# The first weight unit of a one-layer encoder trunk is asked for on ScalarE's DMA queue instead of SyncE's

### What is the reference?

```python
h = _rmsnorm(x, mix_norm[l])
z = h @ w_in[l]
u, v, q, f, i, og, gates = _split_cols(z, IN_SIZES)
a = _gmlp_branch(gelu(u), gelu(v), ...)          # block-causal mixing
b = _hgrn2_branch(q, f, i, og, lower_bounds[l], hg_norm_g[l])   # gated recurrence, state 128x128 per head
y = sigmoid(gate_a) * (a @ w_br_gm[l]) + sigmoid(gate_b) * (b @ w_br_hg[l])
x = x + y @ w_out[l]
x = x + _conv_ffn(_rmsnorm(x, ffn_norm[l]), w_up[l], conv_w[l], conv_b[l], w_down[l])
return _rmsnorm(x, final_norm)
```

### What was edited?

Unit 0 leaves SyncE's list of requests and becomes the first instruction of ScalarE's program, on ScalarE's own DMA queue. It goes to the same buffer and raises the same semaphore. The rest of SyncE's list keeps its order.

```diff
         sp.dma_start(params[:, :], par).then_inc(par_in, 16)
         load_first(0)
-        load_unit(0)
         load_first(1)
         for u in range(1, 5):
             load_unit(u)
...
+        act.dma_start(raw[0][:, :, :], w_units[0]).then_inc(raw_in[0], 16)
         act.wait_ge(consts_made, 2)
         act.activation(lower[:, 1, :], lower[:, 0, :], ACT.Exp).then_inc(exp_made, 1)
```

### Where does the old version spend its time?

One profiled execution on the slowest core, in us unless ns is written; L12 is line 12 of the kernel. 1 busy time (PEld: TensorE's weight loads), 2 busy tenths in 40 slices (PEclk: granted clock), 3 DMA queues, 4 the chain that ended last, 5 costly groups with the idle time before them and its releaser, 6 DMA issues.

```text
span 569.6 us, 10568 instructions; the slowest of 8 cores (568.3 to 569.6 us)
## 1 busy us (share of the span) xinstructions
PE 560.2 (98%) x4300; PEld 539.4 (95%) x4300; DVE 433.2 (76%) x777; ACT 310.9 (55%) x484; POOL 1.7 (0%) x8
## 2 busy tenths in 40 slices
PE   8999999999999999999999999999999999999995
PEld 8999989899998989989999999999999999999994
DVE  3899896786969385936758797889999888876652
ACT  4785647364553314354447553757767666666540
POOL 1000000000000000000000000000000000000000
PEclk9999999999999999999999999999999999999997
DMA  8971214040300004446324664645776666557741
GB/s 252 282 226 48 68 44 112 1 112 22 90 1 2 1 0 130 137 142 185 113 75 127 188 203 151 187 145 152 213 224 195 187 186 185 183 169 227 216 127 74
DMA packets 26912, 76.61 MB, mean 135 GB/s; under 512 B 2288, under 2 KB 9712, under 8 KB 26864
## 3 DMA queue, kind: packets, MB, share of 16 engines
q1 hardware_dynamic: 26864, 75.94, 44.9%
HBM read 74.88 MB, written 1.05 MB: 133 GB/s over the span
## 4 chain that ended last, share of the span: by engine, by line
PE 96%; DMA 2%; DVE 1%; ACT 0%; issue 0%; SPq 0%; DVEq 0%; ACTq 0%
PE bank L1275 23%; PE bank L1268 23%; PE bank L1269 23%; PE bank L1388 5%; PE bank L1389 5%; PE bank L1390 5%; PE bank L1424 2%; DMA raw<-w_units 2%; PE bank L1498 1%; PE bank L1403 1%; PE bank L1482 1%; PE bank L1484 1%; PE bank L1483 1%; PE bank L1361 0%; PE bank L1367 0%; PE bank L1362 0%
## 5 line engine op out<-in xcount | busy, mean ns | idle before, releaser
L763 DVE TENSOR_TENSOR w_lo<-raw,w_hi 128x1024 fp32r<-128x1024 f32 x116 | 141.4, 1221 | 65.0 <-ACT w_hi L445 64.6
L445 ACT ACTIVATE w_hi<-raw 128x1024 fp32r<-128x1024 f32 x116 | 122.5, 1057 | 70.5 <-PE bank L1275 35.0
L1268 PE MATMUL bank<-h_hi,w_hi 128*128 128x258 f32 x528 | 129.6, 283 | 0.0
L1269 PE MATMUL bank<-h_lo,w_hi 128*128 128x258 f32 x528 | 129.3, 282 | 0.0
L1269 PEld LDWEIGHTS bank<-h_lo,w_hi 128*128 128x128 f32 x528 | 99.6, 189 | 0.1
L1268 PEld LDWEIGHTS bank<-h_hi,w_hi 128*128 128x128 f32 x528 | 99.6, 189 | 0.1
L1275 PE MATMUL bank<-h_hi,w_lo 128*128 128x258 f32 x528 | 74.3, 283 | 0.0
L1275 PEld LDWEIGHTS bank<-h_hi,w_lo 128*128 128x128 f32 x528 | 67.9, 189 | 0.0
L1268 PE MATMUL bank<-h_hi,res_hi 128*128 128x256 f32 x248 | 59.0, 281 | 0.0
L1269 PE MATMUL bank<-h_lo,res_hi 128*128 128x256 f32 x248 | 58.1, 277 | 0.0
L1269 PEld LDWEIGHTS bank<-h_lo,res_hi 128*128 128x128 f32 x248 | 46.6, 188 | 0.0
(11 more groups left out here) (285 smaller groups left out, 1037.8 us busy)
## 6 DMA issues: line engine op xcount, KB each, us to landing
raw<-w_units SPq DMA_DIRECT2D x119, 512.0 KB, 3.7
x_in<-x_t SPq DMA_DIRECT2D x7, 1024.0 KB, 8.2
staged<-w_units SPq DMA_DIRECT2D x5, 512.0 KB, 11.8
x_early<-x_t SPq DMA_DIRECT2D x2, 512.0 KB, 8.6
out<-fin SPq DMA_DIRECT2D x4, 256.0 KB, 3.2
masks<-masks_in SPq DMA_DIRECT2D x1, 512.0 KB, 12.5
gm_w<-gm_wt SPq DMA_DIRECT2D x1, 256.0 KB, 14.4
lnb_row<-ln_b SPq DMA_DIRECT2D x1, 256.0 KB, 8.4
```

The costliest lines, as they stand in the source:

```text
L445: act.activation(dst[:, :, :], src[:, :, :], ACT.Copy).then_inc(hi_made, 1)
L763: dve.tensor_tensor(lo[:, :, :], place_of(u)[0][:, :, :], hi[:, :, :].bitcast(F32), ALU.subtract).then_inc(lo_made, 1)
L1268: pe.matmul(dst, hi[:, k, :], rhs_hi(k), start=first and n == 0, stop=False)
L1269: pe.matmul(dst, hi[:, k, :], rhs_lo(k), start=False, stop=False)
```

### How long did it take before?

| what | value |
|---|---|
| time, median of 3 runs | 571.32 us (570.64 to 571.70) |
| the profiled execution's own time | 571.37 us |
| its span, slowest core | 569.6 us (cores 568.3 to 569.6) |
| granted TensorE clock, cores | 0.994 to 0.997 |
| PE busy | 560.2 us, 98% |
| DVE busy | 433.2 us, 76% |
| ACT busy | 310.9 us, 55% |
| DMA, mean over the span | 135 GB/s, 76.61 MB |

### What was predicted before the run?

TensorE was taken to set the time, its first column's start counting almost one for one. Against a possible 0.4 us gain stood a 0.3 to 1.1 us delay; likeliest 571.3 + 0.5 = 571.8 us, range 570.7 to 573.1.

### Faster or slower?

Change in run time: +0.18%.

| | before | changed |
|---|---|---|
| median of 22 executions each | 571.13 us | 572.25 us |
| ratio, 95% interval | 1 | 1.0018 (1.0012 to 1.0024) |
| profiled execution, slowest span | 569.6 us | 570.5 us |
| cores, span | 568.3 to 569.6 us | 567.7 to 570.5 us |
| PE busy | 560.2 us | 560.4 us |

The account below looks back on a forecast made before the run.

Parts of the forecast that it names:

- +0.5 us: Whole kernel: likeliest net change, from TensorE's first column starting later; no change beyond 0.2%, chance 0.68.
- Unit 0 would no longer be waited for: Before ScalarE's cut of unit 0: its 0.4 us idle wait could be given back, TensorE starting at 10.8 us.
- x lands at 9.5 to 10.3 us if the two share evenly: First half of x, sharing DMA engines with unit 0: TensorE starts at 11.5 to 12.3 us, 0.3 to 1.1 later.
- A later start of the first column reaches the end almost one for one: TensorE's first column, started at 11.22 us: any shift reaches the kernel's end nearly in full, since TensorE is almost always busy.
- The slower case: Start of kernel: unit 0 wholly ahead of x, ScalarE's chain 1.6 us later, 572.9 us; slower by over 0.2%: chance 0.25.

### Why was the prediction right in its verdict and partly wrong in its steps?

It said 571.8 us, 570.7 to 573.1, most likely no change beyond 0.2%. Measured were 572.25 us and a ratio of 1.0018 (1.0012 to 1.0024): inside the range, but twice the likeliest +0.5 us, and so close to 0.2% that the interval reaches past it. That it stayed within 0.2% was in part luck. Timed a second time, the changed kernel took 571.92 against 571.20 us, ratio 1.0003 (0.9988 to 1.0017).

In what follows a core is called low when its mean clock over the whole span was 0.993 or less.

- **The main cause, stated outright.** Asked for at once, the 512 KB of unit 0 compete with the parameters and the first half of x. x is seen at a mean of 9.58 instead of 8.02 us and on one core at 11.02 us, so TensorE, whose warm-up ends near 10 us, stands idle before its first column, longest on the cores where x is latest. In the profile two cores, idle for 1.95 and 2.74 us, came back at half clock for some 3.5 us; their first column took 4.46 and 4.20 us instead of 3.65, and they were the slowest two of the eight. The counts bear this out: 29 of 256 cores were low in the changed kernel over two timings, 7 of 296 in the kernel before, and in all 20 executions of the changed kernel that had low cores the slowest was one of them. With 34 instead of 30 warm-up matmuls in the changed kernel the landings stayed late, none of 88 cores was low, and the kernel took 571.47 us, ratio 1.0007 (0.9998 to 1.0017). The other way round, with 24 warm-up matmuls in the kernel before and its landings no later, 30 of 80 cores were low and the time was 571.91 against 571.20 us, ratio 1.0009 (0.9999 to 1.0018). By the times alone neither is shown, since both intervals reach 1.0017 or more and include 1.
- **"Unit 0 would no longer be waited for": right.** The wait ahead of its cut, 0.4 us on core 5 and up to 0.9 us on core 0, is gone on all cores.
- **"x lands at 9.5 to 10.3 us if the two share evenly": right in kind.** The mean was 9.58 us, with 8.43 to 11.02 us over the cores. The parameters show the sharing best: asked for at 0.74 us both times, they were seen at 2.9 to 3.6 us before and at 4.6 to 6.8 us after. That it is the order and moment of the requests and not the queue is shown by two runs. With unit 0 first on SyncE's queue x was seen at a mean of 9.62 us; with unit 0 on ScalarE's queue but asked for at 1.75 us, at 7.56 us.
- **"A later start of the first column reaches the end almost one for one": too strong, and it left out the clock.** The mean start moved by 0.71 us in the profiles. But over the executions compared the mean span of all cores was 568.88 us against 568.55 us before, 0.3 us more. Part of a head start was empty before: cores 2 and 7 began at 10.08 and 9.81 us, then waited 0.5 and 0.6 us for unit 1, and began their second column at 14.38 and 14.41 us, level with cores that had started later. Where the clock fell the move could be more than one for one: core 4 began 0.62 us later than before and ended 1.0 us later. Core 3 began 2.58 us later and ended 2.1 us later.
- **The term mis-sized: +0.5 us.** Executions of the changed kernel without a low core took 571.6 us on average (12 of 32), those of the kernel before 571.1 us (30 of 37): +0.5 us, what was forecast for the late landing. With a low core the changed kernel took 572.4 us (20 of 32), and as that is most of them, the median shows it. The sum had no term for this. The split is an estimate, because the mean clock misses some cores that were at half clock only at the start.
- **The slower case was summed too high.** It let x land near 10.5 us and added 1.6 us, to 572.9. But with the unit already in, ScalarE's 1.30 and 0.65 us lead from there to a start at 12.45 us, 1.2 us later than 11.22, and to 572.5 us; the 0.4 us that was spent waiting for the unit had been counted again. The latest core in the profile did see x at 11.02 us and start at 12.89 us.
- **One core was read for eight.** The sum was made on core 5, where TensorE began at 11.22 us before and at 11.21 us after: by that core the change did nothing. The time is that of the slowest core, which became core 3, with its start moved from 10.31 to 12.89 us. The run with unit 0 first on SyncE's queue shows the same point: nearly the same mean start as the changed kernel (11.50 us), latest core 11.82 us, ratio 1.0002 (0.9988 to 1.0016). There the mean core's span grew by 0.7 us and the slowest core's by only 0.2 us.

What stays open: how much of the 1.0 us would repeat, as the second timing gave 1.0003; and why the latest core was later with ScalarE's queue (12.89 and 12.43 us in two profiles) than with SyncE's (11.82 us in one profile, but 12.38 us in another). These are few profiles, and the intervals of the ratios overlap.

### What carries over to other kernels?

Where a start waits for two loads, look at what moving one to another queue does to the other. Here it only reordered the landings: up to 10.5 us the mean rate over the cores was 203 GB/s with unit 0 on ScalarE's queue and 202 GB/s with unit 0 first on SyncE's (187 GB/s in the kernel before, which asked for it later). So the load with more work behind it (here x, with 1.3 us of ScalarE's rounding and then the 0.6 us cut) should keep its place. A chain of warm-up matmuls should reach close to the latest start over all cores, not that of the core on the page, and has to be looked at anew when a change moves the first landing. It must not outlast the data either: with 36 warm-up matmuls seven of eight cores waited for the warm-up itself. On eight cores compare the slowest, and look at the clock over the first microseconds of each core before explaining a change of 0.2%.

### What did the runs show of the hardware that was not expected?

TensorE's clock fell after idle times that look short, and not each time. Of the profiled cores, some came back at half clock after short idle times before the first column (1.53 us with 24 warm-up matmuls in the kernel before, 1.58 and 1.95 us in the changed kernel) and some at full clock after longer ones: 1.78 and 2.08 us in the changed kernel, 2.65 us with unit 0 first on SyncE's queue, 2.48 and 2.72 us with unit 0 asked for late on ScalarE's queue. So the length of the idle time alone does not decide it; no profiled core that was idle for 1.49 us or less fell. The fall also came after work had begun: in a second profile of the changed kernel core 7's first matmul, at 12.43 us, took 0.38 us, the granted clock was 0.72 from 12.5 to 15.5 us and 0.50 from 15.5 to 17 us. The Trainium skill, in "TensorE: Matmul & The Clock Gate", section "What's actually happening", says that the default state is throttled and activity releases the throttle, with 1.2 and 2.4 GHz as the two levels; the windows that lie wholly inside the slow stretch agree with the lower level, at 0.50. A slow default at the start is not shown: the column of granted clock has 1.00 from the first microsecond on.

What a fall of the clock costs can be read directly. On eleven cores in six profiles the clock fell before or during the first column, and that column took 4.20 to 4.72 us, where cores at full clock throughout took 3.64 to 3.66 us in the same profiles unless they had to wait for unit 1: 0.55 to 1.1 us.

The same number of warm-up matmuls does not last the same time. On every core looked at they went at 6 to 7 in a microsecond at first and at 11 to 12 later, and the pace rose at different moments: near 5 us on core 7 of the kernel before, where the warm-up ended at 10.06 us, and near 7 us on core 1, where it ended at 10.84 us. The granted clock is given as 1.00 over both stretches, so these traces do not say what set the pace.

A transfer's landing differs between cores that run the same program: in the kernel before, the first half of x was seen at 6.63 us on one core and at 8.85 us on another, though each asked for it at 1.19 us.
